# A two-block network on one core: the engines' pieces in another order

## The chip, the core and the metric

The kernel runs on one core of one Trainium2 chip. The metric is the device time of that core for one execution, in microseconds (us); the number for a kernel is the median of its runs.

## The reference

Two blocks of a network are applied one behind the other to one sequence of 256 tokens with 1024 features, all in float32. Cut to what matters:

```python
def first_block(x, mem, ...):
    x = x + token_mixer(rmsnorm(x, g_mix), ...)             # attention and gated delta rule
    x = x + memory_cross_attention(rmsnorm(x, g_cross), rmsnorm(mem, g_mem), ...)
    x = x + peer(rmsnorm(x, g_peer), w_pq, subkeys, peer_u, peer_v)
    return rmsnorm(x, g_final)

def second_block(h, ...):
    h = h + mixer(rmsnorm(h, norm1_g), ...)                  # gated linear attention, spatial gating
    h = h + peer_2(rmsnorm(h, norm2_g), w_q, k1, k2, expert_u, expert_v)
    return rmsnorm(h, final_g)

# peer and peer_2, for 8 heads: 128 x 128 keys, so 16384 experts; 16 experts for a token and head
q = xt @ w_q;  s1 = q[..., 0] @ k1.T;  s2 = q[..., 1] @ k2.T
v1, i1 = top_k(s1, 16);  v2, i2 = top_k(s2, 16)
best, pos = top_k(v1[:, None] + v2[None, :], 16);  expert = i1 * 128 + i2 at pos
act = gelu(expert_u[expert] . xt) * softmax(best)
out = sum over the 128 chosen experts of act * expert_v[expert]
```

## The kernel before

**Tiling and stages.** The tokens lie in two tiles of 128, one token to a partition; tile 0 is the first, tile 1 the second. For each block the stages are: projections with the mixer (and in the first block the cross attention); the norm ahead of the experts (`peer_norm`), whose result goes to `nt_sb` in two halves of 512 features and is transposed by TensorE (L998) and copied by ScalarE (L1552); the queries and scores, and the selection of the experts by DVE (`select`, L2407 to L2481, with `sv_sb`, `su_sb`, `sw_sb`); then the experts' inner products, in two ways at once; the gates; and the values.

**Inner products.** For tile 1 TensorE computes those with all 16384 experts, the *dense stage*: 128 blocks of `ut_sb`, 128 experts each, loaded by SyncE's queue into DR = 4 places (L948) and multiplied with the transposed tokens (L1373). For tile 0 GpSimd gathers the chosen row of `u` for each token, 128 gathers for a block into UR = 8 places of `big_sb` (`rows`, L2734), and a dot product follows each: two of three on DVE (L2494, with a reading of the sum, printed as ISA), the third as a product by GpSimd (`dots`, L2757) with the sum by ScalarE. A gather waits until the dot product of the place's former row is done. In the later part of a block's dense stage TensorE also turns and multiplies gate factors (L1385 and L1392), and behind it the *values stage* adds up the 128 chunks of `v` for both tiles (L1411 and L1425), loaded by SyncE into slots in `sw_sb`, `nt_sb` and `ab_sb` (`values`, L963). The gathers of `vl` rows into `cst_sb` and `spare_sb` (`lows`, L2734 too) serve that stage.

**The norm.** ScalarE squares the residual `x_sb`, DVE adds and scales the sum (`mean`, L2073), GpSimd takes the power minus one half (`rstd` in `norms`, L2698), and DVE multiplies each half by it and by the row of gains (`weighted`, L2076). That row is one partition `row_sb`, loaded by SyncE (`rows`, L919) and spread over the partitions by two matmuls of TensorE (`row`, L1219).

**What sets the order.** Each of the five engines has one program, and a program consists of *strands*: generators such as `select(2, 1)`, `experts(1)`, `peer_norm(1, 1)` or `values(2)` (block, tile). What stands between two `yield`s of a strand is a piece: its waits on semaphores, and one or a few instructions. `paced` gives the n-th piece of a strand a beat, by a straight line between the knots (piece, beat) of the table PACE (L77), and `in_turn` puts the pieces of all strands of one engine out by rising beat:

```python
        (k, b), (m, c) = knots[at], knots[min(at + 1, len(knots) - 1)]
        yield b + (c - b) * (n - k) / (m - k) if m > k else b
...
    while heads:
        first = min(heads, key=lambda x: (x[0], x[1]))
        beat = next(first[2], None)
```

So the beats are no times: they only sort. Within a strand the order is fixed; an engine executes its pieces strictly one behind the other, and a piece's waits travel with it. The pieces are 657 on SyncE's queue, 623 on GpSimd, 1368 on ScalarE, 2275 on DVE and 1778 on TensorE.

Of the kernel before, what the change touches and what calls it, by code (L numbers as in the profile page):

```python
# [66 lines left out]
def paced(strand, knots):  # L67

    at = 0
    for n, _ in enumerate(strand):  # L70
# [2819 lines left out]
```

How the kernel before makes its waits and increments, by code:

```python
    def wait_ge(self, *a):  # L487
        return self
# [267 lines left out]
            def chunk(use, i, done):  # L756
                ring = ring_w2 if second(use) else ring_w
                place, free = ring.take(use, done)
                for f in free:
                    e.wait_ge(*f)
                e.dma_start(place, a["wall"][i]).then_inc(*w_in[ring.index(use)].up(use))
# [1 line left out]
            def early_queries(n, *ready):  # L764
                for r in ready:
                    e.wait_ge(*r)
                e.dma_start(TQ[n], a["wall"][PQ[1] + 4 + n]).then_inc(*tq_in[n].up("q"))
# [1 line left out]
            def keep(l, h, ready):  # L770
                if h == 4:
                    e.wait_ge(*ready)
                e.dma_start(KQ[h - 4], a["wall"][PQ[l] + h]).then_inc(*kq_in[h - 4].up(l))
# [74 lines left out]
            def weights2():  # L849
                for n in range(4):
                    yield 860 + 32 * n
                    e.wait_ge(*val_v.at("gl", 1, STEPS.index((79 + 16 * n, (0, 1)))))
                    chunk(("kv", n), 54 + n, (kv_p, "kv", n, 1))
                for n in range(16):
                    yield 1085 + 3.4 * n if n < 4 else (1097, 1102, 1113, 1119, 1126, 1133, 1139, 1146, 1154, 1159, 1165, 1171)[n - 4]
# [17 lines left out]
                    yield (1204, 1207, 1211, 1215)[n]  # L873
                    square(0, n)
                yield 1220
                query(0, 0)
                query(0, 1)
                e.wait_ge(*proj_p.at("mm", ("in2", 15)))
                for n in range(4):
                    yield 1220.5 + 0.5 * n
```

## Time and profile before

| | |
|---|---|
| median of 3 runs | 2010.49 us (2008.61 to 2014.14) |
| profiled execution, its own time | 2000.48 us |
| its span | 1998.7 us |
| mean granted clock of TensorE in it | 0.989 |
| TensorE busy (matmul; weight load) | 1889.2 us; 1652.4 us |
| DVE, ScalarE, GpSimd busy | 1353.6, 891.2, 794.4 us |
| moved by DMA | 622.89 MB, mean 312 GB/s |

The profiled execution is one more run, and its span is what the trace covers; durations and moments of the trace belong to it, not to the median. PE is TensorE's matmuls and PEld its weight loads, which run beside them. In the first block the dense stage runs from 454.06 to about 800 us of the span and the values stage to about 1060; in the second from about 1340 to 1710, and the values from 1716.26 to the end. A line such as "[1.44 <-POOL sm_sb L2698]" means that the engine stood idle for 1.44 us and that GpSimd's instruction of line 2698 on `sm_sb` ended it. "x4" behind an instruction means four of a kind in a row, taken together.

### The profile page before, as it was taken

The numbers are of one execution on the slowest core, as the hardware profiler recorded it, in microseconds if no ns is written. First come the engines' busy times: TensorE is split into PE (matmuls) and PEld (weight loads), VectorE is DVE, ScalarE is ACT, GpSimd is POOL, SyncE is SP. The second block draws the span as 40 slices with busy tenths as digits, with TensorE's granted clock in tenths as the row PEclk, the third lists the DMA queues.
The fourth block names the chain that finished last, engine by engine and source line by source line (L and its number), as shares of the span: only waits on it lengthen the run. The fifth ranks groups of instructions, "written<-read, shape, count | busy, mean of one in ns | idle before, by whom it ended". The sixth has DMA issues, their size and how long they took to land. (4 is left out here: it accounts for less than half of the span.)

```text
span 1998.7 us, 32943 instructions
## 1 busy us (share of the span) xinstructions
PE 1889.2 (95%) x12722; PEld 1652.4 (83%) x12722; DVE 1353.6 (68%) x2723; ACT 891.2 (45%) x1941; POOL 794.4 (40%) x626
## 2 busy tenths in 40 slices
PE   7999999979988999999999999999898999999998
PEld 7999999879978999766766899989898999676774
DVE  6643542389987858688775343289777989788874
ACT  5555442133326647444443463023233668444442
POOL 0000000167767645354331000047766766555530
PEclk9999999999999999999999999999999999899999
DMA  6433454999999998899997443889999998899996
GB/s 257 148 133 106 175 221 151 373 381 360 406 392 399 387 328 296 315 394 387 399 402 274 148 143 133 315 310 407 409 381 405 405 366 271 320 403 391 390 369 214
DMA packets 154298, 622.89 MB, mean 312 GB/s; under 512 B 19207, under 2 KB 22919, under 8 KB 138782
## 3 DMA queue, kind: packets, MB, share of 16 engines
q1 hardware_dynamic: 96798, 402.65, 53.1%
q0 software_dynamic: 57344, 218.14, 28.6%
q8 instruction: 101, 1.65, 0.3%
q14 instruction: 55, 0.45, 0.1%
HBM read 619.66 MB, written 1.05 MB: 311 GB/s over the span
## 5 line engine op out<-in xcount | busy, mean ns | idle before, releaser
L1373 PE MATMUL bank<-nt_sb,ut_sb 128*128 128x128 f32 x4096 | 495.3, 278 | 47.8 <-DMA ut_sb<-in_ut_dram 40.5
L1373 PEld LDWEIGHTS bank<-nt_sb,ut_sb 128*128 128x128 f32 x4096 | 474.7, 193 | 59.5 <-DMA ut_sb<-in_ut_dram 35.3
L2734 POOL DMA_INDIRECT big_sb<-in_u_dram,idx_sb x256 | 251.7, 983 | 202.6 <-ACT big_sb L1552 54.7
L2698 POOL TENSOR_TENSOR sm_sb<-sm_sb,vec_sb 128x1 f32<-128x1 f32 (+2 forms) x24 | 19.4, 808 | 615.2 <-DVE sm_sb L2073 615.1
L2494 DVE CUSTOM_DVE_ANT_0 big_sb<-big_sb,bank_n 128x1024 f32<-128x1024 f32 x170 | 202.6, 1213 | 60.1 <-DMA big_sb<-in_u_dram,idx_sb 57.0
L1552 ACT ACTIVATE big_sb<-bank 128x512 f32<-128x512 f32 (+12 forms) x282 | 130.1, 477 | 232.0 <-PE bank L1373 56.9
L2757 POOL TENSOR_TENSOR big_sb<-big_sb,nt_sb 128x1024 f32<-128x1024 f32 x86 | 207.2, 2411 | 45.9 <-DMA big_sb<-in_u_dram,idx_sb 41.6
L991 PE MATMUL bank<-n_hi,w_hi 128*128 128x256 f32 x608 | 177.9, 293 | 4.8 <-DVE n_lo L2070 4.8
L1552 ACT ACTIVATE big_sb<-big_sb 128x1024 f32<-128x1024 f32 (+2 forms) x132 | 116.4, 885 | 142.3 <-POOL big_sb L2757 134.9
L1425 PE MATMUL bank_n<-v_hi,g_hi 128*128 128x384 f32 x240 | 178.4, 743 | 0.0
L992 PE MATMUL bank<-n_hi,w_lo 128*128 128x256 f32 x608 | 174.3, 287 | 0.0
L993 PE MATMUL bank<-n_lo,w_hi 128*128 128x256 f32 x608 | 174.2, 286 | 0.0
L2734 POOL DMA_INDIRECT spare_sb<-in_vl_dram,idx_sb x102 | 119.7, 1174 | 135.9 <-DVE x_sb L2076 105.3
L2070 DVE TENSOR_TENSOR g_lo<-big_sb,g_hi 128x256 fp32r<-128x256 f32 x240 | 102.5, 427 | 104.5 <-ACT g_hi L1552 99.9
L2734 POOL DMA_INDIRECT cst_sb<-in_vl_dram,idx_sb x102 | 127.4, 1249 | 111.2 <-DVE x_sb L2076 101.6
L2070 DVE TENSOR_TENSOR w_lo<-big_sb,w_hi 128x2048 fp32r<-128x2048 f32 x46 | 105.3, 2289 | 93.7 <-ACT w_hi L1552 93.7
L1552 ACT ACTIVATE v_hi<-nt_sb 128x512 fp32r<-128x512 f32 x120 | 75.8, 632 | 142.1 <-DMA nt_sb<-in_v_dram 57.0
L1411 PE MATMUL bank<-nt_sb,big_sb 128*128 128x512 f32 x260 | 132.8, 592 | 1.6 <-DMA nt_sb<-in_v_dram 1.6
L991 PEld LDWEIGHTS bank<-n_hi,w_hi 128*128 128x128 f32 x608 | 119.0, 196 | 8.2 <-DVE n_lo L2070 5.2
L1552 ACT ACTIVATE w_hi<-big_sb 128x2048 fp32r<-128x2048 f32 x46 | 87.8, 1909 | 73.2 <-PE bank L993 66.8
L992 PEld LDWEIGHTS bank<-n_hi,w_lo 128*128 128x128 f32 x608 | 119.1, 196 | 0.2 <-issue 0.2
L993 PEld LDWEIGHTS bank<-n_lo,w_hi 128*128 128x128 f32 x608 | 118.9, 196 | 0.0
(270 smaller groups left out, 4076.2 us busy)
## 6 DMA issues: line engine op xcount, KB each, us to landing
ut_sb<-in_ut_dram SPq DMA_DIRECT2D x256, 512.0 KB
big_sb<-in_wall_dram SPq DMA_DIRECT2D x119, 1024.0 KB, 9.5
...
big_sb<-in_u_dram,idx_sb POOLq DMA_INDIRECT x256
...
```

The costliest lines, as they stand in the source:

```text
L991: e.matmul(out, lh(k), rh(k), start=k == 0, stop=False)
L992: e.matmul(out, ll(k), rh(k), start=False, stop=False)
L993: i = e.matmul(out, lh(k), rl(k), start=False, stop=k == 7)
L1373: i = e.matmul(hs(bk, c % 4), UT[:, c % DR, k * 128:(k + 1) * 128], TN[1][:, k, :], start=k == 0, stop=k == 7)
L1411: i = e.matmul(total[1][0], GM[:, 1, c, :], VSL[vslot(s)][:, 0:RAW_COLS], start=s == 0, stop=s == LAST[1])
L1425: i = e.matmul(total[1][1] if t else total[0], x[:, w, :], y[:, b, (0 if t else FD - RAW_COLS):], start=part == 0 and s == 0, stop=False)
L1552: return e.activation(out, in_, func, bias=bias, scale=scale, **kw)
L2070: return e.tensor_tensor(out, x, y, op)
L2494: e.tensor_tensor_reduce(g, g, NP[:, :], 1.0, 0.0, ALU.mult, ALU.add, H[:, k:k + 1]).then_inc(*dot_v.up("dot", l, k))
L2698: return e.tensor_tensor(out, x, vec(V_MHALF) if n == 1 else vec(V_MHALF).broadcast_to([128, n]), ALU.pow)
L2734: return e.indirect_dma_start(out, None, table, bass.IndirectOffsetOnAxis(ap=IDX[:, k:k + 1], axis=0))
L2757: e.tensor_tensor(UB[k % UR], UB[k % UR], N[:, 0, :], ALU.mult).then_inc(*dot_g.up("dot", l, k))
```

## The change

The diff changes numbers of the table PACE alone, and the table is twelve lines shorter, so each line number of the code behind it is smaller by 12 (L2698 is now L2686). No strand, instruction, wait or buffer is changed. Compared as sequences, 70 pieces stand elsewhere on SyncE's queue, 99 on GpSimd, 484 on ScalarE, 1673 on DVE and 280 on TensorE. Lines of the tables of SyncE, GpSimd, DVE and TensorE that the next part speaks of ("..." stands for the others):

```diff
@@ -77,346 +77,334 @@
 PACE = {
     "sync": {
...
-        ('rows',): ((0, 106.5), (1, 810.2), (2, 1002.8), (3, 1069.7), (4, 1110.8), (5, 1672.1),),
...
+        ('rows',): ((0, 97.7), (1, 818.5), (2, 1027.2), (3, 1077.4), (4, 1084.1), (5, 1705),),
...
-        ('peer_norm', 1, 1): ((0, 440.7), (1, 443.4), (2, 443.8), (3, 447),),
...
-        ('peer_norm', 2, 1): ((0, 1309.4), (1, 1317.9), (3, 1320.6),),
...
+        ('peer_norm', 1, 1): ((0, 439), (1, 443.4), (3, 445.7),),
...
+        ('peer_norm', 2, 1): ((0, 1318.6), (1, 1325.3), (3, 1327),),
...
-        ('row', 'final', 2, 1733): ((0, 1690.9),),
...
+        ('row', 'final', 2, 1733): ((0, 1719.9),),
```

Three places in the orders of the engines follow, each before and after. A row is a line of the code, the operation, what it writes and reads, its size, and how many of it stand in a row.

**Place 1, GpSimd around the norm of tile 1 in the first block** (L2698, now L2686, is the norm's power; L2734, now L2722, gathers; L2757, now L2745, is the product of a dot product). Before:

```order
L2757 TENSOR_TENSOR big_sb<-big_sb,nt_sb 128x1024
L2734 DMA big_sb<-in_u_dram,idx_sb 128x1024 x5
L2698 TENSOR_TENSOR sm_sb<-sm_sb,vec_sb 128x1
L2757 TENSOR_TENSOR big_sb<-big_sb,nt_sb 128x1024
L2734 DMA big_sb<-in_u_dram,idx_sb 128x1024 x5
L2757 TENSOR_TENSOR big_sb<-big_sb,nt_sb 128x1024
```

After:

```order
L2745 TENSOR_TENSOR big_sb<-big_sb,nt_sb 128x1024
L2722 DMA big_sb<-in_u_dram,idx_sb 128x1024 x4
L2686 TENSOR_TENSOR sm_sb<-sm_sb,vec_sb 128x1
L2722 DMA big_sb<-in_u_dram,idx_sb 128x1024 x2
L2745 TENSOR_TENSOR big_sb<-big_sb,nt_sb 128x1024
L2722 DMA big_sb<-in_u_dram,idx_sb 128x1024 x4
```

The norm's power was followed at once by a product; now two gathers stand between them. On DVE, in the same place, one MATCH_REPLACE and then the first half of `nt_sb` stood behind the mean, and nine instructions of the selection between the halves; now three and three do.

**Place 2, DVE around the norm of tile 1 in the second block** (L2494, now L2482, is a dot product; the rows with `su_sb`, `sv_sb`, `sw_sb`, `ef_sb` and `idx_sb` are the selection; `x_sb` is the residual, L2076, now L2064, with `nt_sb` a half of the norm). Before:

```order
L2494 ISA big_sb,h_sb<-big_sb,bank_n 128x1024
L2494 ISA h_sb 128x1
L2073 TENSOR_SCALAR su_sb<-su_sb 128x32 x2
L2073 TENSOR_SCALAR sv_sb<-su_sb 128x32 x2
L2070 TENSOR_TENSOR sv_sb<-su_sb,sv_sb 128x32
L2070 TENSOR_TENSOR sw_sb<-sv_sb,vec_sb 128x1024
L2070 TENSOR_TENSOR sw_sb<-sw_sb,sv_sb 128x1024
L2070 TENSOR_TENSOR x_sb<-x_sb,bank 128x512
L2473 TENSOR_REDUCE ef_sb<-sw_sb 128x2x32
L2494 ISA big_sb,h_sb<-big_sb,bank_n 128x1024
L2494 ISA h_sb 128x1
L2073 TENSOR_SCALAR sm_sb<-sm_sb 128x1
```

Behind these rows stand the first half of `nt_sb`, a dot product, the index (`idx_sb`) and the second half. After:

```order
L2058 TENSOR_TENSOR sw_sb<-sv_sb,vec_sb 128x1024
L2061 TENSOR_SCALAR sm_sb<-sm_sb 128x1
L2482 ISA big_sb,h_sb<-big_sb,bank_n 128x1024
L2482 ISA h_sb 128x1
L2058 TENSOR_TENSOR sw_sb<-sw_sb,sv_sb 128x1024
L2461 TENSOR_REDUCE ef_sb<-sw_sb 128x2x32
L2058 TENSOR_TENSOR x_sb<-x_sb,bank 128x512
L2064 SCALAR_TENSOR_TENSOR idx_sb<-ef_sb 128x32
L2482 ISA big_sb,h_sb<-big_sb,bank_n 128x1024
L2482 ISA h_sb 128x1
L2061 TENSOR_SCALAR sm_sb<-sm_sb 128x1
L2064 SCALAR_TENSOR_TENSOR nt_sb<-x_sb,sm_sb,row_sb 128x512 x2
```

The selection's small steps now stand ahead of the dot product, the reduction ahead of the residual's second half, and the two halves of the norm one behind the other.

**Place 3, SyncE's queue between the dense stage and the values stage of the second block** (`row_sb` is the row of final gains; `in_v_dram` are the values' chunks). Before:

```order
L948 DMA ut_sb<-in_ut_dram 128x1024 x124
L919 DMA row_sb<-in_rows_dram 1x1024
L963 DMA sw_sb<-in_v_dram 128x1024 x2
L963 DMA nt_sb<-in_v_dram 128x1024 x3
L963 DMA ab_sb<-in_v_dram 128x1024
```

After:

```order
L936 DMA ut_sb<-in_ut_dram 128x1024 x124
L951 DMA sw_sb<-in_v_dram 128x1024
L907 DMA row_sb<-in_rows_dram 1x1024
L951 DMA sw_sb<-in_v_dram 128x1024
L951 DMA nt_sb<-in_v_dram 128x1024 x3
L951 DMA ab_sb<-in_v_dram 128x1024
```

The row of gains is loaded behind the first chunk. On TensorE its two matmuls (L1219, now L1207) stood ahead of the values stage and now stand behind the first 19 pieces of it.

## Rows read from the trace of the kernel before

**Rows 1.** The page, section 1: busy time of each engine.
```profile
PE 1889.2 (95%) x12722; PEld 1652.4 (83%) x12722; DVE 1353.6 (68%) x2723; ACT 891.2 (45%) x1941; POOL 794.4 (40%) x626
```

**Rows 2.** Who waited for whom, TensorE: us in total, times, longest.
```profile
PE bank L1373 <- DMA ut_sb<-in_ut_dram: 40.5, 48, 2.5
...
PE bank L998 <- DVE nt_sb L2076: 12.5, 4, 8.1
```

**Rows 3.** Busy time by stretch: stretch, length, five engines, TensorE's clock, DMA share, GB/s.
```profile
445.00:450.00 5.00, 1.09 (x4) 0.72 (x4) 4.33 (x13) 0.24 (x1) 4.52 (x5) 0.58 0.75 280
450.00:455.00 5.00, 3.53 (x17) 3.56 (x18) 4.96 (x29) 2.75 (x5) 2.34 (x3) 0.50 0.91 283
1335.00:1340.00 5.00, 3.70 (x19) 3.51 (x20) 4.06 (x8) 1.19 (x2) 4.38 (x4) 0.67 0.77 254
1500.00:1640.00 140.00, 128.12 (x1102) 124.41 (x1101) 117.71 (x220) 78.77 (x230) 96.00 (x72) 1.00 1.01 399
```

**Rows 4.** Timeline, 440 to 456 us: start, duration, engine, instruction, idle before.
```profile
444.08 0.94 POOL L2734 DMA_INDIRECT big_sb<-in_u_dram,idx_sb  x1 [0.30 <-DVE h_sb L2494]
...
445.03 0.60 POOL L2698 TENSOR_TENSOR sm_sb<-sm_sb,vec_sb 128x1 f32<-128x1 f32 x1
...
445.59 2.35 POOL L2757 TENSOR_TENSOR big_sb<-big_sb,nt_sb 128x1024 f32<-128x1024 f32 x1
...
445.67 2.83 DVE L2076 SCALAR_TENSOR_TENSOR nt_sb<-x_sb,sm_sb,row_sb 128x512 f32<-128x512 f32 x1 [1.44 <-POOL sm_sb L2698]
...
448.64 1.09 PE L998 MATMUL bank<-cst_sb,nt_sb 128*128 128x128 f32 x4 [8.06 <-DVE nt_sb L2076]
...
450.60 0.73 DVE L2076 SCALAR_TENSOR_TENSOR nt_sb<-x_sb,sm_sb,row_sb 128x512 f32<-128x512 f32 x1
...
451.47 1.09 PE L998 MATMUL bank<-cst_sb,nt_sb 128*128 128x128 f32 x4 [1.75 <-DVE nt_sb L2076]
...
452.35 1.91 PE L1352 MATMUL bank<-sub_sb,sw_sb 128*128 128x128 f32 x8
...
452.60 0.60 ACT L1552 ACTIVATE nt_sb<-bank 128x512 f32<-128x512 f32 x1 [2.24 <-PE bank L998]
...
454.06 2.24 PE L1373 MATMUL bank<-nt_sb,ut_sb 128*128 128x128 f32 x10
```

**Rows 5.** Timeline, 1326 to 1340 us.
```profile
1326.15 1.22 DVE L2494 CUSTOM_DVE_ANT_0 big_sb<-big_sb,bank_n 128x1024 f32<-128x1024 f32 x1 [3.05 <-DMA big_sb<-in_u_dram,idx_sb]
...
1330.36 0.68 DVE L2070 TENSOR_TENSOR x_sb<-x_sb,bank 128x512 f32<-128x512 f32 x1
...
1330.96 1.21 DVE L2473 TENSOR_REDUCE ef_sb<-sw_sb 128x64 f32<-128x1024 bf16 x1
...
1333.51 0.57 POOL L2698 TENSOR_TENSOR sm_sb<-sm_sb,vec_sb 128x1 f32<-128x1 f32 x1 [0.84 <-DVE sm_sb L2073]
...
1336.03 0.75 DVE L2076 SCALAR_TENSOR_TENSOR nt_sb<-x_sb,sm_sb,row_sb 128x512 f32<-128x512 f32 x1
```

**Rows 6.** Timeline, the broadcast of the first block, then 1709 to 1718 us.
```profile
830.97 1.98 PE L1219 MATMUL bank<-row_sb,cst_sb 1*128 1x512 f32 x4
...
1709.64 0.24 SPq L919 DMA_DIRECT2D row_sb<-in_rows_dram  x1
...
1709.93 0.81 SPq L963 DMA_DIRECT2D sw_sb<-in_v_dram  x2
...
1712.58 3.75 PE L1219 MATMUL bank<-row_sb,cst_sb 1*128 1x512 f32 x4 [2.97 <-DMA row_sb<-in_rows_dram]
...
1714.22 0.63 ACT L1552 ACTIVATE v_hi<-sw_sb 128x512 fp32r<-128x512 f32 x1 [3.49 <-DMA sw_sb<-in_v_dram]
...
1716.26 2.08 PE L1411 MATMUL bank<-sw_sb,big_sb 128*128 128x512 f32 x2
```

**Rows 7.** Who waited for whom: gathers that wait for DVE's dot products.
```profile
POOL big_sb L2734 <- DVE h_sb L2494: 34.4, 24, 6.9
```

**Rows 8.** Timeline, 1638 to 1642 us: the first tile's scores are transposed.
```profile
1639.55 0.30 PE L1385 MATMUL bank<-cst_sb,h_sb 128*128 128x128 f32 x1 [0.58 <-DVE h_sb L2070]
```

More of the change, by code:

```diff
@@ L96 @@
-        ('values', 2): ((0, 1691.3), (6, 1693.4), (126, 1946.4), (135, 1955.9),),
-        ('store',): ((0, 1957.6), (1, 1957.8),),
+        ('weights',): ((0, 0.35), (4, 0.84), (5, 14.3), (6, 18.29), (7, 27.25), (8, 35.57), (10, 48.37), (11, 56.01), (12, 62.18), (13, 68.92),
[7 rows of a table added]
+        ('rows',): ((0, 97.7), (1, 818.5), (2, 1027.2), (3, 1077.4), (4, 1084.1), (5, 1705),),
+        ('subkeys',): ((0, 129.9), (1, 325.6), (2, 383.3), (3, 489),),
+        ('dense', 1): ((0, 394.9), (1, 405.5), (3, 405.7), (4, 438.7), (5, 452.4), (20, 490.9), (21, 500.6), (24, 506.5), (25, 517.1), (28, 526.8),
+            (66, 624.9), (91, 701.7), (104, 727.1), (127, 796),),
@@ new lines @@
+        ('values', 1): ((0, 799.8), (1, 810.5), (6, 814.1), (36, 883.3), (118, 1056.5), (127, 1074.7), (135, 1082.3),),
+        ('dense', 2): ((0, 1242.1), (1, 1262.9), (3, 1269.9), (4, 1306.9), (5, 1333.3), (12, 1346.9), (13, 1356.6), (23, 1378.1), (28, 1396.9),
+            (58, 1476.5), (61, 1490.1), (81, 1539.6), (108, 1625.2), (115, 1640), (127, 1682.7),),
+        ('values', 2): ((0, 1685.6), (1, 1705), (6, 1707.1), (14, 1728.4), (126, 1961.9), (135, 1971.4),),
+        ('store',): ((0, 1973.2), (1, 1973.3),),
@@ new lines @@
+        ('gates', 1, 0): ((0, 697.1), (1, 721.1), (3, 722.9), (4, 727.6), (11, 735.4), (12, 740), (32, 761.8), (51, 793.6), (65, 808.1),),
+        ('values', 1): ((0, 812.9), (239, 1069.9),),
+        ('row', 'final', 1, 789): ((0, 833.9),),
+        ('row', 'ln', 1, 971): ((0, 1041.8),),
+        ('final', 1, 0): ((0, 1070.3), (1, 1071),),
+        ('final', 1, 1): ((0, 1089.3), (1, 1097),),
+        ('norm_2',): ((0, 1081), (2, 1084.3), (3, 1099.6), (5, 1100.9), (6, 1115.2), (7, 1115.7),),
+        ('keys',): ((0, 1097.7), (4, 1111.5), (5, 1122), (6, 1122.4), (7, 1134.9),),
@@ L220 @@
+        ('gates', 2, 0): ((0, 1627), (1, 1633.9), (4, 1638.3), (39, 1673.3), (51, 1690), (65, 1704.6),),
+        ('values', 2): ((0, 1706), (15, 1726.8), (239, 1959),),
+        ('row', 'final', 2, 1734): ((0, 1781.8),),
+        ('final', 2, 0): ((0, 1959.4), (1, 1965.7),),
+        ('final', 2, 1): ((0, 1970.1), (1, 1985.1),),
     },
     "vector": {
-        ('norm_x', 0): ((0, 0), (1, 5.2), (7, 10), (8, 14),),
-        ('norm_x', 1): ((0, 7.3), (5, 11.2), (6, 14.6), (7, 15.2),),
-        ('splits',): ((0, 9.4), (1, 9.5), (2, 11.8), (3, 15.8), (4, 18), (5, 32.6), (6, 37.8), (8, 53.4), (9, 59.2), (11, 67.2), (12, 82.2), (13, 87),
[4 rows of a table removed]
@@ new lines @@
+        ('dense', 1): ((0, 461.9), (2, 485.2), (4, 486.4), (6, 514.8), (8, 528.1), (9, 551.5), (10, 551.5), (11, 581), (12, 581), (13, 597),
+            (14, 642.7), (15, 644.2), (17, 677.8), (20, 705), (22, 714.1), (23, 750.1), (25, 752.1), (26, 762), (27, 789.2), (29, 790.4), (30, 801.9),
+            (31, 802.5),),
+        ('gates', 1, 0): ((0, 698.2), (1, 701.4), (2, 708.6), (3, 710.6), (4, 720.8), (5, 737.1), (17, 759.2), (19, 764.1), (20, 776.7), (24, 784.5),
+            (25, 791), (31, 799.1),),
@@ new lines @@
+        ('gates', 1, 0): ((0, 720.8), (1, 726.8), (4, 733.6), (6, 741.4), (11, 750.1), (12, 754.9), (13, 755.9), (16, 764.6), (17, 769.5),
+            (18, 770.4), (20, 776.3), (21, 783), (22, 786), (23, 786.9), (24, 791.8), (27, 796.6), (32, 809.2),),
+        ('values', 1): ((0, 812.1), (122, 884.6), (481, 1073.7), (489, 1079.4), (496, 1093.6),),
+        ('row', 'final', 1, 788): ((0, 834),),
+        ('row', 'ln', 1, 970): ((0, 1040.6),),
+        ('norm_2',): ((0, 1087.3), (1, 1093.1), (2, 1106.3), (3, 1106.7),),
@@ L420 @@
+        ('values', 2): ((0, 1704.6), (22, 1723.3), (481, 1962.8), (489, 1968.5), (496, 1981.7),),
+        ('row', 'final', 2, 1733): ((0, 1719.9),),
     },
```

400 lines of the change are left out of this document (186 added, 214 removed), and 203 rows, old and new, of the table PACE.

## The prediction, made before the changed kernel ran

> **What bounds the kernel now.** I read the busy shares first. TensorE has work in its pipe for 95% of the span [rows 1], so a new order can at most return the rest, some 110 us, and what the clock loses. Every engine executes its pieces strictly in the order of its table, so the question is where TensorE waits, for what, and whether that piece comes earlier or later now. The table of waits gives the sizes [rows 2]: 40.5 us for blocks of `ut_sb` that the DMA has not landed, and 12.5 us for the normalised tokens that DVE writes to `nt_sb`; a third wait, 2.97 us for the row of gains before the last values stage, is in the timeline [rows 6]. The table of stretches tells of what kind they are [rows 3]: from 1500 to 1640 us the DMA engines are busy all the time (1.01), so there a late block is a matter of bytes; from 445 to 455 us, where TensorE idles longest, they are not full (0.75, 0.91).
>
> **The change, part by part.** Nothing is added or removed; no duration of an instruction should move but by what runs beside it. Three places stand where TensorE waits.
>
> Place 1, second token tile of the first block [rows 4]. DVE must write both halves of `nt_sb` before TensorE can transpose them and start the dense stage at 454.06. Now: GpSimd computes the norm (445.03, 0.60), then at once a product of 2.35 us (445.59 to 447.94). The first half, started at 445.67, takes 2.83 us where the second takes 0.73: it ends one such 0.73 after the product does. It stood behind GpSimd's product. TensorE idles 8.06 us and, nine short instructions of DVE later, 1.75 us more. After the change GpSimd issues two gathers (0.94 each, 0.30 between) ahead of the product, which then starts at 445.63 + 2 x 1.24 = 448.1; the nine short instructions between the halves become three. So the first half takes 0.73 and ends at 446.40. Nine short ones took 450.60 - 448.50 = 2.10 us, three take 0.70, and the second half runs from 447.1 to 447.8, in front of the product. TensorE starts its transposes 0.14 after a half is written (448.64 - 448.50), so the second starts at 447.97, ends at 449.06, ScalarE copies it by 449.10 + 0.60 = 449.70, and with 0.14 more the dense stage starts at 449.84 in place of 454.06: **-4.2 us**. The score matmuls (1.91 us now, between transposes and dense stage) move ahead of the transposes, into the idle time; their own chain is covered there, since the projections before them end 8.06 us before 448.64. The two gathers that go ahead cost the product 2.5 us; only one dot product waits for it. Two DVE instructions more stand between the sum of squares and the norm; they hide, for GpSimd is in a gather until 445.03 anyway. Bounds: 0, if what is won is lost again to the DMA, and -6.5 with the clock (below).
>
> The GPSIMD Engine Reference of the Trainium skill (section 8, Key points) names contention between GpSimd and DVE instructions "with two SBUF inputs", which is what both halves are; the 2.83 us agrees. By this rule the second half has to reach DVE before the product does. By my times it has 0.3 to 1.0 us of room. If it misses, it starts at 448.1 + 2.35 = 450.5, the dense stage follows 0.73 + 0.14 + 1.09 + 0.04 + 0.60 + 0.14 later at 453.2, and the place brings 0.9 us, not 4.2.
>
> Place 2, the same tile in the second block [rows 5]. DVE idles 3.05 us until 1326.15 for a gathered row, and six pieces of the selection stand behind that dot product. In the new order they stand ahead of it and fit into the idle time: from its end at 1327.37 to 1330.36 are 2.99 us, in which one product stands too (taken to be as long as the dot product, 1.22), so 1.8 us are left for the six. The dot product (1.22), the product (1.22) and the reduction (1.21), which now precedes, bring the residual's second half to 1329.8, 0.5 earlier than 1330.36. Behind it comes one dot product, not a reduction and one, so the mean is 1.3 earlier; but GpSimd is in a product until 1333.51 - 0.84 = 1332.67, so the norm is 0.8 earlier. Then the two halves follow each other, with no dot product and no index (1.22 and a little) between: the second starts at 1334.1 in place of 1336.03. TensorE's second transposes start 2.0 earlier and all behind them: **-2.0 us**, bounds 0 and -3.2.
>
> Place 3, dense stage to values stage of the second block [rows 6]. TensorE waits for the row of gains, broadcasts it (four records, 3.75 us at half clock), and starts the values at 1716.26, though ScalarE had the first slot in hand at 1714.22. SyncE now issues the first slot ahead of the row (1709.64, not 1709.93), so the values can start at 1713.9: -2.3 us. But the broadcast is not gone, it stands 19 pieces further in a stage that TensorE fills; at 830.97 the same broadcast took 1.98 us there. Net **-0.3 us**, bounds -2.3 and +2.0.
>
> All other moves are priced at nothing. Those on TensorE permute pieces whose inputs are long ready; the cover is the stage's own work, and if it goes the next late thing is `ut_sb`. On SyncE, weights of the second block are loaded a few value slots later, with the values between as cover. DVE's and ScalarE's many swaps (selection against dot products, gates against dense copies) are on engines that are busy 68% and 45% [rows 1]; what they can cost is a rival. Sum: -4.2 - 2.0 - 0.3 = **-6.5 us**. Against the profiled execution (span 1998.7, its time 2000.5) that is 1994.0; that execution was 10 us under the median of 2010.5, which the number is made for: **2004.0 us**.
>
> **Rivals.** *Absorbed by the DMA.* The earlier dense stages ask for their blocks earlier, and behind both places the engines are full. What speaks for it: 1.01 in the long stretch [rows 3], 40.5 us of waits for blocks [rows 2], and in the second block TensorE waits 0.58 us for the last dot product [rows 8], so there the gather stream ends the wait. Against: from 445 to 455 the DMA has room worth 0.25 x 5 + 0.09 x 5 = 1.7 us. Both places gone: 2010.5 - 0.3 = 2010.2 us. The missed slot of place 1 ends nearly here too (2007.3).
>
> *The clock stays up.* TensorE's granted clock is 0.58 of full from 445 to 450, 0.50 to 455, and 0.67 from 1335 to 1340, in and after the idle times [rows 3, 4]; half is 1.2 GHz of 2.4. Shorter idle times might spare it: half of the 3.53 us busy at 0.50, half of the 1.09 before it, and in the second block a third of 3.70 make 1.8 + 0.5 + 1.2 = 3.5 us more: 2000.5 us. Against: after the change TensorE still idles 4 to 5 us before the transposes (440.58 to 446.54, less the score matmuls). The Trainium skill (TensorE: Matmul & The Clock Gate, Part 1) ties the half rate to how busy the engine was lately and calls the moment of the switch variable between runs; by it this gain is possible but not owed to the order.
>
> *The gather stream ends later, slower than before.* DVE now runs most of the second tile's selection ahead of dot products; a dot product that comes later frees its slot later, and GpSimd's gather waits for it. Now these waits sum to 34.4 us in 24 waits over both blocks [rows 7]. In the second block the last dot product has no slack [rows 8]. Were that block's half, 17.2 us, doubled, the end would be 17.2 - 6.5 = 10.7 us later: 2021.2 us. It decides once the last dot product is 12.5 us later than now. Against: DVE itself waits for gathered rows, 3.05 us in one place [rows 5], so it has time to catch up.
>
> *No effect where it counts*: the pieces moved are not those waited for, 2010.5 us.
>
> **How the numbers follow.** A difference of 0.3% (6 us) is about what a measurement of this kernel can tell from none. The forecast, places 1 to 3 kept: 0.40. Clock as well: 0.09. Absorbed or missed: 0.31. Gather stream or another such collision: 0.17. No effect: 0.03. Faster is the first two, 0.49; same 0.34; slower 0.17. The forecast lies only 0.5 us beyond the limit, so half a microsecond lost at each place makes it "same". The range takes the clock's 2000.5 with 3.5 us to spare, for places that I priced at nothing and that may be better ordered too, and above it the absorbed case and the milder half of the slower one: 1997 to 2017 us.
>
> **What would show it.** Place 1: the first half of `nt_sb` in 0.73 to 0.75 us, the product behind both, the dense stage 4 us earlier relative to the projections before it. Place 2: the halves back to back, 2.0 us. Place 3: no wait of TensorE for the row of gains. Survival: the wait for `ut_sb` stays near 40.5 us; if it grows by 4 to 6, the gain was absorbed. Wrong side: more than 34.4 us of gathers waiting for DVE, and a wait of several us at the transposed scores of the first tile where 0.58 stands now.

## The result, and the profile after

The changed kernel is **slower**, by half a per cent to one per cent: 2020.47 us against 2011.3 us (medians of 6 runs each), ratio 1.0049 with a 95% interval of 1.0025 to 1.0073. Two further comparisons, on two chips, gave 1.0076 (1.0051 to 1.0102) and 1.0104 (1.0082 to 1.0126), so the loss is 9 to 19 us in the medians. The forecast was 6.5 us faster, and the time lies above the stated range.

The page of the profiled execution (its time 2021.44 us, span 2019.6), busy times:

```profile
PE 1898.3 (94%) x12722; PEld 1663.3 (82%) x12722; DVE 1351.9 (67%) x2723; ACT 891.3 (44%) x1941; POOL 807.1 (40%) x626
```

Against [rows 1] TensorE has the same instructions and is busy 9.1 us longer; the span is 20.9 us longer, of which some 10 are the lead of the profiled execution of before over its median. Who waited for whom on TensorE (us in total, times, longest), to be read against [rows 2]:

```profile
PE bank L1361 <- DMA ut_sb<-in_ut_dram: 33.2, 40, 3.5
PE bank L1380 <- ACT sw_sb L1540: 8.1, 9, 2.9
PE bank L1373 <- DVE gate_sb L2058: 7.8, 1, 7.8
...
PE bank L1340 <- DVE su_sb L2402: 7.1, 1, 7.1
...
PE bank L986 <- DVE nt_sb L2064: 2.5, 2, 1.8
```

The wait for `nt_sb` fell from 12.5 us to 2.5, and the one for blocks of `ut_sb` from 40.5 to 33.2. Two waits for DVE, of one time each, are new: 7.1 us at the scores (L1340), and 7.8 us at L1373, which turns the second tile's gates in the second block's dense stage. A gather now waits longer for DVE's dot products than in [rows 7]:

```profile
POOL big_sb L2722 <- DVE h_sb L2482: 60.1, 26, 9.3
```

**Place 1 after**, timeline (start, duration, engine, instruction, idle before), answering to [rows 4]:

```profile
445.83 0.57 POOL L2686 TENSOR_TENSOR sm_sb<-sm_sb,vec_sb 128x1 f32<-128x1 f32 x1 [1.37 <-DVE sm_sb L2061]
...
446.47 0.74 DVE L2064 SCALAR_TENSOR_TENSOR nt_sb<-x_sb,sm_sb,row_sb 128x512 f32<-128x512 f32 x1
...
447.81 2.08 PE L1340 MATMUL bank<-sub_sb,sw_sb 128*128 128x128 f32 x8 [7.09 <-DVE su_sb L2402]
447.85 0.74 DVE L2064 SCALAR_TENSOR_TENSOR nt_sb<-x_sb,sm_sb,row_sb 128x512 f32<-128x512 f32 x1
...
449.42 2.37 POOL L2745 TENSOR_TENSOR big_sb<-big_sb,nt_sb 128x1024 f32<-128x1024 f32 x1
449.68 1.92 PE L986 MATMUL bank<-cst_sb,nt_sb 128*128 128x128 f32 x8
...
452.32 2.05 PE L1361 MATMUL bank<-nt_sb,ut_sb 128*128 128x128 f32 x8 [0.73 <-issue]
```

Both halves take 0.74 us, in front of the product. But the scores, now ahead of the transposes, wait 7.09 us for the selection to free their bank, and hold up the transposes: the first half is ready at 447.21, they start at 449.68. From the end of the projections to the dense stage it is 11.6 us (447.81 - 7.09 = 440.72 to 452.32) instead of 13.5 (440.58 to 454.06): 1.9 us won, not 4.2. A second thing is missing too: GpSimd stood idle 1.37 us for DVE's mean, and the norm started at 445.83, not at 445.03.

**Place 2 after**, timeline, answering to [rows 5]:

```profile
1342.31 0.57 POOL L2686 TENSOR_TENSOR sm_sb<-sm_sb,vec_sb 128x1 f32<-128x1 f32 x1 [1.40 <-DVE sm_sb L2061]
...
1342.92 1.42 DVE L2064 SCALAR_TENSOR_TENSOR nt_sb<-x_sb,sm_sb,row_sb 128x512 f32<-128x512 f32 x2 [0.69 <-POOL sm_sb L2686]
...
1343.81 1.29 PE L986 MATMUL bank<-cst_sb,nt_sb 128*128 128x128 f32 x8 [0.66 <-DVE nt_sb L2064]
```

The halves are back to back, and TensorE idles 0.66 us; all eight transposes take 1.29 us, where four took 1.09 at half rate in [rows 4].

**The dense stage of the second block**, timeline of DVE, GpSimd and TensorE around the new wait:

```profile
1530.39 5.39 DVE L2061 TENSOR_SCALAR sv_sb<-su_sb 128x32 f32<-128x32 uint32 x2
...
1539.79 2.00 DVE L2058 TENSOR_TENSOR gate_sb<-gate_sb,sv_sb 128x32 f32<-128x32 f32 x1
```

```profile
1531.07 4.66 POOL L2745 TENSOR_TENSOR big_sb<-big_sb,nt_sb 128x1024 f32<-128x1024 f32 x2
...
1539.39 2.35 POOL L2745 TENSOR_TENSOR big_sb<-big_sb,nt_sb 128x1024 f32<-128x1024 f32 x1
```

```profile
1541.94 0.45 PE L1373 MATMUL bank<-cst_sb,gate_sb 128*128 128x128 f32 x1 [7.81 <-DVE gate_sb L2058]
```

Two small DVE instructions that elsewhere take 0.27 us take 5.39 and end with GpSimd's pair of products (1535.73), and the last step of the gates takes 2.00 us, not 0.19, and ends with the next product (1541.74). By the records the pair starts 0.7 us ahead of the first product (1530.39, 1531.07) and would have been over before it; why it is held all the same these rows do not tell, but e8 below shows that the products are the cause. What cost 2 us in [rows 4] at the norm adds up here to 6.9 us (5.12 and 1.81), on the one chain that TensorE now waits for.

**Place 3 after**: on SyncE's queue and TensorE

```profile
1729.33 0.33 SPq L951 DMA_DIRECT2D sw_sb<-in_v_dram  x1
...
1735.45 2.05 PE L1399 MATMUL bank<-sw_sb,big_sb 128*128 128x512 f32 x2 [6.15 <-issue]
...
1746.96 1.98 PE L1207 MATMUL bank<-row_sb,cst_sb 1*128 1x512 f32 x4
```

The wait for the row of gains is gone, and TensorE stands idle for 6.15 us ahead of the first slot: from issue to start 6.1 us, where [rows 6] have 6.3 (1709.93 to 1716.26) with the broadcast inside. The broadcast's 1.98 us now come on top.

### The profile page after: what moved, and what is told of

Same layout as the page of the kernel before. It is cut to its first block, busy times and chain, and to the rows that moved or that the text cites. A ratio compares the mean times of both kernels' runs of the same rounds, so it can differ in the third digit from the quotient of the medians.

```text
span 2019.6 us, 32943 instructions
## 1 busy us (share of the span) xinstructions
PE 1898.3 (94%) x12722; PEld 1663.3 (82%) x12722; DVE 1351.9 (67%) x2723; ACT 891.3 (44%) x1941; POOL 807.1 (40%) x626
## 4 chain that ended last, share of the span: by engine, by line
PE 38%; DMA 7%; DVE 6%; issue 3%; ACT 1%; POOL 1%; another core or an unknown queue 0%; DVEq 0%; SPq 0%; POOLq 0%; ACTq 0%
PE bank L1399 8%; PE bank L1413 6%; PE bank L1361 5%; PE bank_n L1413 5%; DMA ut_sb<-in_ut_dram 3%; PE bank L1325 2%; PE bank L979 2%; PE bank L980 2%; PE bank L981 2%; PE bank L1222 1%; PE bank L1444 1%; DVE big_sb L2482 1%; DMA sw_sb<-in_v_dram 1%; DMA nt_sb<-in_vl_dram,idx_sb 1%; PE bank L1380 1%
## 5 line engine op out<-in xcount | busy, mean ns | idle before, releaser
L1361 PE MATMUL bank<-nt_sb,ut_sb 128*128 128x128 f32 x4096 | 497.5, 279 | 39.3 <-DMA ut_sb<-in_ut_dram 33.2
L2722 POOL DMA_INDIRECT big_sb<-in_u_dram,idx_sb x256 | 253.7, 991 | 203.9 <-DVE h_sb L2482 60.1
L2686 POOL TENSOR_TENSOR sm_sb<-sm_sb,vec_sb 128x1 f32<-128x1 f32 (+2 forms) x24 | 19.8, 827 | 619.4 <-DVE sm_sb L2061 619.4
L2482 DVE CUSTOM_DVE_ANT_0 big_sb<-big_sb,bank_n 128x1024 f32<-128x1024 f32 x170 | 203.1, 1215 | 38.9 <-DMA big_sb<-in_u_dram,idx_sb 33.0
L2745 POOL TENSOR_TENSOR big_sb<-big_sb,nt_sb 128x1024 f32<-128x1024 f32 x86 | 206.2, 2402 | 49.1 <-DMA big_sb<-in_u_dram,idx_sb 46.5
L2722 POOL DMA_INDIRECT spare_sb<-in_vl_dram,idx_sb x102 | 119.8, 1174 | 139.9 <-DVE x_sb L2064 103.3
L2722 POOL DMA_INDIRECT cst_sb<-in_vl_dram,idx_sb x102 | 131.3, 1287 | 99.3 <-DVE x_sb L2064 86.3
L1325 PE MATMUL bank<-nt_sb,big_sb 128*128 128x128 f32 x1024 | 121.6, 278 | 3.5 <-issue 3.2
L1325 PEld LDWEIGHTS bank<-nt_sb,big_sb 128*128 128x128 f32 x1024 | 118.7, 194 | 5.0 <-issue 4.7
```

Of the source, the lines that this page charges most:

```text
L1325: i = e.matmul(hs(bk, 2 * (h % 2) + c), w[:, k * 256 + c * 128:k * 256 + (c + 1) * 128], TN[t][:, k, :], start=k == 0, stop=k == 7)
L1361: i = e.matmul(hs(bk, c % 4), UT[:, c % DR, k * 128:(k + 1) * 128], TN[1][:, k, :], start=k == 0, stop=k == 7)
L2482: e.tensor_tensor_reduce(g, g, NP[:, :], 1.0, 0.0, ALU.mult, ALU.add, H[:, k:k + 1]).then_inc(*dot_v.up("dot", l, k))
L2722: return e.indirect_dma_start(out, None, table, bass.IndirectOffsetOnAxis(ap=IDX[:, k:k + 1], axis=0))
L2745: e.tensor_tensor(UB[k % UR], UB[k % UR], N[:, 0, :], ALU.mult).then_inc(*dot_g.up("dot", l, k))
```

## The experiments

All times are compared with runs of the kernel before on the same chip. These vary (1997 to 2016 us in 35 runs on one chip), so a few us show only in the intervals, and in **stretches** of the profiles. The table gives the stretches in us, each from one first matmul of TensorE to the next: the first dense matmul (dense 1, dense 2), the turns of the second and first tile's gates (A, B in the first block, C, D in the second), the first values matmul, and the first transpose of the second block's mixer. To the left the orders are old in all or nearly all places, to the right mostly new; but e11 and e15 have the old order from B to values 1, e14 and e15 from C to the end, and e6 and e8 have an edit ahead of C. Each column is one execution.

```
                    before     e1     e9    e10    e12 | after     e5    e13     e8     e6    e11    e14    e15
start to dense 1     454.1  455.5  452.2  455.5  454.3 | 452.3  454.4  451.3  449.5  449.2  451.3  449.4  450.9
dense 1 to A         145.7  145.2  146.6  146.7  147.7 | 146.8  149.3  147.9  149.0  149.4  145.8  148.3  147.2
A to B               127.0  126.6  128.0  126.5  125.8 | 128.7  126.7  127.5  127.0  127.6  129.3  127.7  124.6
B to values 1         89.7   89.6   90.0   90.9   93.6 |  95.2   97.4   98.1   98.7   95.3   89.8   96.4   91.8
values 1 to mixer    275.8  274.7  274.9  274.8  276.1 | 277.2  277.6  275.2  274.6  277.5  275.1  276.5  278.8
mixer to dense 2     247.2  252.3  252.4  244.1  249.0 | 245.6  245.7  245.6  245.8  245.7  242.6  244.1  245.7
dense 2 to C         187.3  187.6  186.1  187.6  189.4 | 196.1  197.7  194.8  192.6  185.6  199.6  197.1  186.0
C to D               112.7  115.1  114.1  115.2  114.2 | 117.2  117.5  117.0  117.4  118.2  118.8  115.1  118.8
D to values 2         76.7   76.3   74.3   77.9   75.5 |  76.3   76.8   82.4   78.9   78.5   78.2   76.8   78.7
values 2 to end      282.4  282.6  285.1  284.1  290.1 | 284.2  283.0  283.9  284.1  284.8  283.3  282.6  282.0
```

Three rows separate the two sides: the tail of the first dense stage (some +6; e12, at 93.6, lies between), the mixer to the second dense stage (-1 to -10), and the second dense stage up to the gates (+7 to +12 without e6, e8 and e15). C to D is some 3 us longer, but two profiles of one order, before and e1, differ there by 2.4, and e15, with the old order, has 118.8.

In the kernels of mixed orders the table's beats are the pieces' ranks in the wanted order, so that nothing but the order changes, as in this line of e3 (DVE):

```diff
-        ('mixer2', 1): ((0, 1266.91), (1, 1292.74), (3, 1297.79), (4, 1306.7), (5, 1314.96),),
+        ('mixer2', 1): ((0, 1290), (1, 1323), (2, 1330), (3, 1332), (4, 1358), (5, 1378),),
```

**e1, before again.** No change of order.

> The orders of before unchanged, written as other numbers (each piece's rank): a second profile of before. The first profiled execution was 10 us under the median. Theory A (the two profiles can be compared stage by stage): TensorE's first dense stage, start to first values chunk, takes 362.4 us again and the second 376.8. Theory B (the lead of that execution lies in the dense stages, where the DMA decides): this profile shows one or both of them 4 to 10 us longer. Ratio 1.000.

Ratio 1.0021 (0.9999 to 1.0043), 4.8 us in the medians; profiled at 2007.39 us. As no order was changed, a difference of this size shows nothing by itself, and that holds for e4, e9 and e12 below. The dense stages of both profiles agree within 3 us; the 5 us that most part them lie between the mixer and the second dense stage. Theory A holds, and theory B named the wrong stage.

**e2 to e4, the new order up to a cut.** Edit: each engine's sequence is that of after up to a beat, and that of before behind it. The beat is 449, ahead of the first dense stage, in e2, the end of the first block in e3, and the start of the second dense stage in e4.

> All engines in the new order up to the start of the first dense stage (beat 449), in the old order behind it: place 1 alone, with the small moves ahead of it. Profile of after: dense stage starts 1.7 us earlier, since the score matmuls that went ahead of the transposes wait for DVE. If the gain survives, -1.7 us (0.999); if the DMA absorbs it, 0.

> New order for the whole first block, old one for the second. Theory A (stage differences of the two profiles are real): the first block costs +7.9 us, ratio 1.004. Theory B (before's profiled execution was ahead there by chance): between -2 and +2 us.

> New order up to the start of the second dense stage, places 1 and 2 included, old one behind it. Both theories: 2 us below the run with only the first block in the new order, since place 2 brought 2.2 us between the two stages in the profile of after. Theory A: +6 us against before; theory B: -4 to 0. The loss of the changed kernel, 10 us, is then in what this one leaves in the old order: the second dense stage, where TensorE waits 7.8 us for the gates of the second tile.

Ratios: 1.0026 (1.0005 to 1.0048), 1.0040 (1.0018 to 1.0062), 1.0015 (0.9994 to 1.0036). The first dense stage starts earlier in two of the three profiles (451.7, 448.3, 454.1 us), and that brings no time: e2 was expected at 0 or -1.7 us and is 5.7 us slower in the medians. e3 agrees with theory A, +7.9 expected and 9.3 measured. e4 lies 5.0 us below e3, where 2 was expected, and 4.3 above before, between the two theories. So the first block costs a few us, place 2 gives some back, and most of the loss is in what e4 leaves old.

**e5, the changed kernel again.**

> The changed kernel once more, as the base of the next three. If the wait of TensorE for the second tile's gates belongs to the order, it is there again, 6 to 9 us; if it was chance of one execution, it is below 2 us. Ratio to before 1.004 to 1.008.

Ratio 1.0076 (1.0051 to 1.0102); the wait for the gates is 7.9 us (7.8 in the first profile of after, 8.0 in e13). It belongs to the order.

**e6, dot products behind the selection.** Edit, as DVE's order shows it (four times two rows move):

```diff
-L2482 ISA big_sb,h_sb<-big_sb,bank_n 128x1024
-L2482 ISA h_sb 128x1
...
 L2058 TENSOR_TENSOR gate_sb<-gate_sb,sv_sb 128x32
+L2482 ISA big_sb,h_sb<-big_sb,bank_n 128x1024
+L2482 ISA h_sb 128x1
```

> Changed kernel, one edit in DVE's order of the second block: four dot products (73 to 79 without those of GpSimd) stand behind the last piece of the second tile's selection, not between its last twelve. Theory S (TensorE's wait for the gates is paid in full): the gates come 4 x 1.15 = 4.6 us earlier and the kernel is 4 to 5 us faster than the changed one. Theory G (the gather stream sets the end of the stage): the same dot products are later, GpSimd's gathers wait longer for them, and the gain is lost before the gates of the first tile: within 1 us.

2019.06 us against 2027.08 of e5, on one chip (ratios to before 1.0048, 1.0028 to 1.0068, and 1.0076). By the spread of the single runs the gain is 2 to 14 us. Timeline of the place:

```profile
1526.13 0.19 DVE L2058 TENSOR_TENSOR gate_sb<-gate_sb,sv_sb 128x32 f32<-128x32 f32 x1
```

```profile
1530.20 0.27 PE L1373 MATMUL bank<-cst_sb,gate_sb 128*128 128x128 f32 x1
```

The gates are ready 4 us before TensorE turns them, and the wait is gone; the stretch is 185.6 us. It shrank by 12.1 us, more than the 4.6 of the moved dot products: the last step of the gates takes 0.19 us here and not 2.00, so that collision with GpSimd's product is gone from this place too. Theory S holds in direction and exceeds its size; G falls.

**e7, dot products into an idle time of DVE.** Edit, in DVE's order:

```diff
 L2058 TENSOR_TENSOR gate_sb<-gate_sb,sv_sb 128x32
+L2482 ISA big_sb,h_sb<-big_sb,bank_n 128x1024
+L2482 ISA h_sb 128x1
...
 L2395 MAX sv_sb<-bank 128x8 x4
...
-L2482 ISA big_sb,h_sb<-big_sb,bank_n 128x1024
-L2482 ISA h_sb 128x1
```

> Changed kernel, one edit in DVE's order of the second block: the dot products 44 to 49 (four are DVE's) stand ahead of the second quarter of the second tile's selection, as before, where DVE idles 6.3 us for scores of TensorE. Theory S': DVE's idle time before the gates falls by some 5 us, GpSimd's wait of 9.3 us for a dot product at 1458 goes, the gates come 4 to 5 us earlier and so does the end. Rival: DVE is held up again by the next scores (4.2 us of idle at 1490 grow), gain 0 to 2 us.

Ratio 1.0079 (1.0050 to 1.0107): no gain. The stretch from dense 2 to C took 200.7 us, not less than the 197.7 of e5, and the two collisions are there again to the digit:

```profile
1531.66 5.39 DVE L2061 TENSOR_SCALAR sv_sb<-su_sb 128x32 f32<-128x32 uint32 x2
1532.34 4.66 POOL L2745 TENSOR_TENSOR big_sb<-big_sb,nt_sb 128x1024 f32<-128x1024 f32 x2
...
1541.05 2.00 DVE L2058 TENSOR_TENSOR gate_sb<-gate_sb,sv_sb 128x32 f32<-128x32 f32 x1
...
1543.20 0.45 PE L1373 MATMUL bank<-cst_sb,gate_sb 128*128 128x128 f32 x1 [8.79 <-DVE gate_sb L2058]
```

My theory S' fell, and its rival came true: DVE's waits for scores in this stretch sum to 28.8 us as in e5 (28.9), and the longest is 13.8 us (9.9 in e5). The idle time that was filled stood again at the next scores. That the collision travels along, as a dot product of DVE frees a slot, the gather fills it and GpSimd's product follows, is my reading; no run separates it.

**e8, three light products.** Edit; dot products 76, 79 and 82 of the second block are not computed:

```diff
+                    if l == 2 and k in LIGHT:
+                        e.tensor_tensor(UB[k % UR][:, 0:32], UB[k % UR][:, 0:32], N[:, 0, 0:32], ALU.mult).then_inc(*dot_g.up("dot", l, k))
+                    else:
...
```

> Changed kernel, three of GpSimd's products (dot products 76, 79 and 82 of the second block) are done on 32 of 1024 columns, so these three dot products are not computed. They are the ones that ran beside the last pieces of the second tile's selection, where a DVE instruction of 0.13 us took 5.30 and one of 0.19 took 2.00. Theory C (contention is the larger part of the 7.8 us wait): the gates come 5 to 7 us earlier and the kernel is as much faster. Theory O (the order alone, DVE's idle time for scores and the dot products in between): below 2 us.

2015.30 us against 2027.08 of e5 (ratio to before 1.0030, 1.0006 to 1.0054). The place:

```profile
1532.48 0.35 DVE L2062 TENSOR_SCALAR sv_sb<-su_sb 128x32 f32<-128x32 uint32 x2
...
1536.93 0.19 DVE L2059 TENSOR_TENSOR gate_sb<-gate_sb,sv_sb 128x32 f32<-128x32 f32 x1
...
1537.27 0.45 PE L1374 MATMUL bank<-cst_sb,gate_sb 128*128 128x128 f32 x1 [4.68 <-DVE gate_sb L2059]
```

The stretch is 5.1 us shorter than in e5 (192.6, 197.7), in the range of theory C. The time fell by 11.8 us in the medians (5 to 16 by the spread of the single runs), which the stretch does not account for; three products less are also some 7 us less work of GpSimd. The wait still has 4.7 us, so O probably has a share: DVE's idle time for scores. In the profile of after DVE waited four times for them in this stretch, 22.7 us, where in the profile of before it was three times, 8.0 us. DVE's waits, profile of after, 1346 to 1542 us, and profile of before, 1340 to 1527:

```profile
DVE sv_sb L2395 <- PE bank L1340: 22.7, 4, 7.1
```

```profile
DVE sv_sb L2407 <- PE bank L1352: 8.0, 3, 5.9
```

**e9, place 1 by itself.** Edit, GpSimd's and DVE's order:

```diff
 L2698 TENSOR_TENSOR sm_sb<-sm_sb,vec_sb 128x1
-L2757 TENSOR_TENSOR big_sb<-big_sb,nt_sb 128x1024
-L2734 DMA big_sb<-in_u_dram,idx_sb 128x1024 x5
+L2734 DMA big_sb<-in_u_dram,idx_sb 128x1024 x2
+L2757 TENSOR_TENSOR big_sb<-big_sb,nt_sb 128x1024
+L2734 DMA big_sb<-in_u_dram,idx_sb 128x1024 x3
...
-L2076 SCALAR_TENSOR_TENSOR nt_sb<-x_sb,sm_sb,row_sb 128x512
+L2076 SCALAR_TENSOR_TENSOR nt_sb<-x_sb,sm_sb,row_sb 128x512 x2
```

> Kernel before, place 1 by itself, without the moves on TensorE: on GpSimd the product stands behind two gathers, on DVE the nine instructions of the selection behind the second half of nt_sb. By my sum the first half takes 0.73 us, not 2.83, and the dense stage starts 4 us earlier. Theory K (the gain is kept): the kernel is 4 us faster than before, 0.998. Theory D (absorbed): the stage from its start to the turn of the second tile's gates, 145.5 us in two profiles of before, is 3 to 4 us longer, as in the seven profiles with the new order ahead of it (149.1 us on average), and the kernel takes what it took, within 1 us.

Ratio 1.0014 (0.9998 to 1.0030): no gain in time. The mechanism is there (both halves in one row):

```profile
447.29 1.41 DVE L2076 SCALAR_TENSOR_TENSOR nt_sb<-x_sb,sm_sb,row_sb 128x512 f32<-128x512 f32 x2 [1.67 <-POOL sm_sb L2698]
...
450.37 2.07 PE L1352 MATMUL bank<-sub_sb,sw_sb 128*128 128x128 f32 x8 [0.24 <-issue]
...
452.23 3.99 PE L1373 MATMUL bank<-nt_sb,ut_sb 128*128 128x128 f32 x25
```

From the end of the projections to the dense stage it is 10.1 us, where it is 13.5 in the first profile and 13.3 in e1: 3.2 to 3.4 us won, with the scores left where they were. The dense stage starts 1.8 us earlier than in the first profile (452.23, 454.06) and 3.3 earlier than in e1, and its stretch to A is 1 us longer. It did not go to the DMA as theory D has it: TensorE's waits for blocks are 36.6 us (40.5 and 38.6 in the two profiles of before). Where the rest went, one profile does not show.

**e10, place 2 by itself.** Edit: before, with the sequence of after between the beats 1075 and 1330.9 on all engines.

> Kernel before, with the new order only from the end of the first block's values to the start of the second dense stage (place 2 and the mixer ahead of it). In profiles that stretch took 245.6 to 245.8 us in the new order and 247.2 to 252.4 in the old one. Theory K: the kernel is 2 to 4 us faster than before (0.998 to 0.999). Theory D: absorbed in the second dense stage, within 1 us.

2000.95 us against 2006.09: ratio **0.9968** (0.9950 to 0.9986), faster than both kernels. The stretch takes 244.1 us and the one behind it 187.6, as before: nothing absorbed there. Timeline:

```profile
1335.69 1.42 DVE L2076 SCALAR_TENSOR_TENSOR nt_sb<-x_sb,sm_sb,row_sb 128x512 f32<-128x512 f32 x2 [0.69 <-POOL sm_sb L2698]
...
1336.59 1.29 PE L998 MATMUL bank<-cst_sb,nt_sb 128*128 128x128 f32 x8 [0.90 <-DVE nt_sb L2076]
```

The gain is larger than the forecast 2.0 us, because the first profile of before, from which I worked, was a lucky one. In five others with the old order here (e1, e2, e3, e9, e12) GpSimd's product is there at the same time as a product of DVE's selection, ahead of the residual's second half, and DVE's takes 3.3 to 3.4 us, not 1.2. In e1 and in the first profile:

```profile
1331.39 2.35 POOL L2757 TENSOR_TENSOR big_sb<-big_sb,nt_sb 128x1024 f32<-128x1024 f32 x1 [0.58 <-issue]
...
1331.43 3.40 DVE L2070 TENSOR_TENSOR sw_sb<-sw_sb,sv_sb 128x1024 bf16<-128x1024 bf16 x1
```

```profile
1329.22 1.23 DVE L2070 TENSOR_TENSOR sw_sb<-sw_sb,sv_sb 128x1024 bf16<-128x1024 bf16 x1
...
1329.48 3.19 POOL L2757 TENSOR_TENSOR big_sb<-big_sb,nt_sb 128x1024 f32<-128x1024 f32 x1 [0.89 <-issue]
```

In the first profile DVE's product had started before GpSimd's, and GpSimd's took 3.19 us in place of 2.35. In all eleven profiles with the new order DVE's product takes 1.2 us. From the end of TensorE's projections to the dense stage it is 5.9 us in the first profile, 7.6 to 7.9 in the five others, and 2.6 to 3.0 in the eleven. Part of e10's gain may be the clock, whose mean was 0.988 in its runs and 0.986 in those of before.

**e11, old tail of the first dense stage.** Edit: after, with the sequence of before from the first block's turn B to its values on all engines.

> Changed kernel, with the old order from the first tile's gates to the values of the first block. That stretch took 89.6 to 91.2 us in the old order (three profiles) and 94.1 to 98.7 in the new one (seven), TensorE idle 4.1 to 5.9 against 7.0 to 8.9. Theory T (a loss of its own that I had priced at nothing): 90 us here, and the kernel 5 to 6 us faster than the changed one. Rival: the stretch is short because of what stands ahead of it, and stays at 95.

The stretch is 89.8 us, as in theory T. The ratio to before is 1.0055 (1.0035 to 1.0074); the changed kernel gave 1.0049, 1.0076 and 1.0104 in its three comparisons, none of them made together with e11, so the expected gain of 5 to 6 us is not shown in the time. TensorE's waits in this stretch, in the profile of after (727 to 824 us), are

```profile
PE bank L1380 <- ACT row_sb L1540: 2.7, 1, 2.7
...
PE bank L1380 <- ACT sw_sb L1540: 1.6, 2, 1.1
PE bank L1380 <- ACT ab_sb L1540: 1.4, 3, 0.9
```

5.7 us for gate factors that ScalarE had not scaled yet; in e11 one of these waits, of 1.4 us, is left.

**e12, place 3 by itself.** Edit, SyncE's order (on TensorE the two matmuls of the row stand behind piece 18 of the values):

```diff
 L948 DMA ut_sb<-in_ut_dram 128x1024 x124
+L963 DMA sw_sb<-in_v_dram 128x1024
 L919 DMA row_sb<-in_rows_dram 1x1024
-L963 DMA sw_sb<-in_v_dram 128x1024 x2
+L963 DMA sw_sb<-in_v_dram 128x1024
```

> Kernel before, place 3 by itself: the first slot of values is loaded ahead of the row of gains, and the row is spread over the partitions behind 19 pieces of the values stage. By my sum -0.3 us, between -2.3 and +2.0. In the changed kernel the pause between the last gate product and the first value was 6.2 us against 6.7, and the values stage 1.3 us longer. Expected: within 1 us, no gain.

Ratio 1.0018 (1.0000 to 1.0037), 2.8 us in the medians: no gain, and no more than e1 gave with no change at all. TensorE:

```profile
1725.47 2.04 PE L1411 MATMUL bank<-sw_sb,big_sb 128*128 128x512 f32 x2 [4.44 <-issue]
...
1731.53 0.69 PE L1425 MATMUL bank_n<-v_hi,g_lo 128*128 128x384 f32 x1 [3.26 <-DVE g_lo L2070]
```

The values start 4.44 us behind the gates, some 2.2 us sooner than before, and then wait 3.26 us for DVE, which stood behind gathered rows of its `lows` strand. That the broadcast had covered such a wait is what this suggests; in the profiles of after TensorE's waits for `g_lo` are at most 1.3 us each.

**e13 to e15, does the account close?** Edits: e14 is after up to turn C, before behind it; e15 is e14 with the edits of e6 and e11 as well.

> The changed kernel as the base of the next two, on the same chip. 1.005 to 1.008 of before; TensorE waits 7 to 9 us for the gates of the second tile.

> Changed kernel up to the turn of the second tile's gates in the second block, old order from there to the end, place 3 included. That turn to the turn of the first tile's gates took 112 to 115 us in the old order and 117 to 119 in the new one, and place 3 by itself cost 3.7 us. If both are losses of the order: 5 to 8 us faster than the changed kernel. If the longer stretch is what the late gates leave behind (the wait of 7.8 us stays here), 0 to 3 us.

> Changed kernel with each loss that the runs have shown put back: old order from the first tile's gates to the values of the first block (6 us in the profiles), the four dot products behind the selection (7 us), old order from the second tile's gates to the end (4 to 8 us). If the account is complete, what is left is places 1 and 2: 3 to 6 us faster than before, 0.997 to 0.9985. If it stays above 1.002, a loss of 4 us or more is still missing from it.

On one chip: e13 2029.37 us, ratio 1.0104 (1.0082 to 1.0126); e14 2018.18, 1.0058 (1.0028 to 1.0088); e15 2008.86, 0.9996 (0.9979 to 1.0013). The three repairs take back 20.5 us, the whole loss. The end of the kernel gives 11 us in the medians of e13 and e14, but e14's seven runs reach from 2013 to 2029 us, C to D became only 1.9 us shorter, and D to values 2 took 82.4 us in e13 and 76.3 and 76.8 in the two other profiles of its order. From C to the end those two take 477.7 and 477.3 us, the two of before 471.8 and 474.0: by the stretches the end costs 3 to 6 us, and what else e14 gained is not explained. Places 1 and 2, which are still in e15, should have left it 3 to 6 us faster than before; that is not seen, and C to D stays at 118.8 there.

## Why the prediction was wrong

**What bounds.** Right in kind: TensorE waits decide. The first block's and the second block's dense stages were both read only for their start and for their DMA.

**Place 1 (-4.2).** DVE's part came out as computed (0.74 us for the first half, forecast 0.73; product behind both). The step that failed is that the scores' "own chain is covered there": I took TensorE's end for their condition, but their bank was held by DVE's selection until 447.81. Had they not stood in front, the second transposes would have followed the second half (ready at 448.59) by 0.14 us and the dense stage would have started at 450.6, not 452.32: 1.7 us. The second step is that the two DVE instructions ahead of the mean "hide" behind GpSimd's gather: GpSimd idled 1.37 us for the mean, and the norm came 0.8 us later, in part by the two instructions (from the sum of squares to the end of the mean it was 1.9 us, not 1.3), in part as the sum itself was 1.2 us later. Both steps together leave 1.9 us of 4.2 in this profile. It is one profile: the dense stage starts at 448.3 to 454.4 us in the twelve with the new order there, 451.3 on average, and at 454.1 to 455.5 in the four with the old one. The bound of 0 is what the time shows (e9, e2), but not its reason: by my own sign a loss to the DMA would have made the wait for `ut_sb` grow by 4 to 6 us, and it fell, to 33.2 us here and 36.6 in e9. Where the start's gain goes is open.

By the Trainium skill (SBUF — State Buffer, section "Who interferes with whom") a DVE instruction with two SBUF inputs, or one in a 2-port mode such as a `tensor_scalar` may enter, waits for all of a GpSimd instruction that holds the shared pair. The 5.39 us of a TENSOR_SCALAR with one input agree in kind with the second clause, which I had not weighed; that it is held though its record starts 0.7 us ahead of the product's is not explained by it. The summary that I cited for place 1, in the GPSIMD Engine Reference of the Trainium skill (section 8, Key points), names both, and I argued from the first alone.

**Place 2 (-2.0).** Right, and undersized: the halves are back to back as forecast, and e10 is 5.1 us faster. The profiles with the old order there take 247.2 to 252.4 us in six, those with the new one 242.6 to 245.8 in eleven. I worked from the shortest of the old ones; in the five others DVE's product was held by GpSimd's for 2 us more, and with the new order that does not occur (e10). The new order has a smaller collision of its own: the index, 0.19 us before, takes 1.0 to 1.6 us in all eleven. Whether the other moves between the mixer and the dense stage share in the gain is not separated.

**Place 3 (-0.3, bounds -2.3 and +2.0).** Not confirmed: +2.8 us in the medians of e12, with an interval from 0 to 7, which can't be told from my bounds. In its profile the start of the values was 2.2 us sooner, as I had it; what I left out is what is late next, `g_lo` on DVE, 3.26 us. In the profile of after the start was hardly sooner (6.15 us of idle time, against 2.97 and the broadcast's 3.75), and the broadcast's 1.98 us remained.

**"All other moves are priced at nothing".** This is the step that failed most: a term put at nothing that measured some 20 us (e13 to e15). It hid three losses: the tail of the first dense stage (6 us in the profiles), the gates of the second tile (8 us between e5 and e6), and the end (11 us between e13 and e14, 3 to 6 by the stretches, place 3 among it). They were not measured on one chip and do not simply add up: one by one they make 25 us, all three together 20.5. I had named DVE's and ScalarE's swaps as a rival only, on the ground of 68% and 45% busy; but a share says nothing of a chain: DVE's path from the start of the second dense stage to the gates had 1.0 us of slack in the profile of before (0.3 to 0.8 in five others with the old order, and none in e2 and e10, where TensorE waited 0.7 and 0.6 us), and I never looked at that wait, because there was none:

```profile
1524.95 0.90 DVE L2070 TENSOR_TENSOR gate_sb<-gate_sb,sv_sb 128x32 f32<-128x32 f32 x1
...
1526.85 0.27 PE L1385 MATMUL bank<-cst_sb,gate_sb 128*128 128x128 f32 x1
```

**The rivals.** "The gather stream ends later" gave 2021.2 us, next to the measured time, and had 0.17. That the number fits is luck. One of its signs came true (gathers wait 60.1 us for dot products, not 34.4), the other and the mechanism did not: TensorE does not wait at the first tile's turn. It waits for the selection, which stands on the same DVE. Absorption by the DMA is not seen at either place: the waits for `ut_sb` did not grow, and e10 kept its gain.

The clock did not stay up: its mean fell from 0.989 to 0.981 in the first pair of profiles, and over all runs from 0.986 (112 runs of before, 0.981 to 0.990) to 0.981 (24 of after, 0.976 to 0.987). Among the runs of before on one chip, each 0.001 less goes with 1.3 to 1.6 us more. By that, an estimate, some 7 of the 9 to 19 us go with the lower clock. Whether it is a cause, or follows from TensorE's new waits, no run separates.
